# One pass over the weights for the last prompt tile and the sample tile

## The edit

The sample tile is prepared (`sample.pre`) before the third stage of the third prompt tile, and has buffers of its own for its activations. In the last prompt tile each input projection is followed by the same projection for the 16 samples, with the same weight piece, into a PSUM bank of its own, from which VectorE copies it to `z_s`. The sample tile's stages read `z_s`. Its first stage is cut into steps that stand between the steps of the last prompt tile's third stage, five to one. Its third stage uses the pieces that the last prompt tile left in the ring. The ring thus goes through the pieces four times, not five, and there is one buffer for temporaries fewer.

```diff
-NTMP = 12
+NTMP = 11
-ZIPK = 4
+ZIPK = 5
...
+    uT_s = sb([128, 8, NS], BF16, "uT_s")
+    mixT_s = sb([128, 16, NS], BF16, "mixT_s")
+    pT_s = sb([128, 2, NS], BF16, "pT_s")
+    z_s = sb([128, 40, NS], F32, "z_s")
+    b_zs = [Buf(f"zs{j}") for j in range(40)]
...
-    all_pieces = mk_pieces(False) * (SEQ // TN) + mk_pieces(True)
+    all_pieces = mk_pieces(False) * (SEQ // TN)
...
-            if self.is_sample:
-                self.sample_state()
-            elif self.is_first:
+            if self.is_first:
...
-        def inproj(self, ps, wsl):
+        def inproj(self, ps, wsl, j):
             N = self.N
             for kc in range(8):
                 P.add("pe", lambda e, kc=kc: e.matmul(ps.t[:, :N], lhsT=wsl.t[:, kc * 128:(kc + 1) * 128],
-                                                      rhs=uT[:, kc, :N], start=(kc == 0), stop=(kc == 7)),
-                      reads=[wsl.b, b_uT], writes=[ps.b])
+                                                      rhs=self.uT[:, kc, :N], start=(kc == 0), stop=(kc == 7)),
+                      reads=[wsl.b, self.b_uT], writes=[ps.b])
+            if self.comp is not None:
+                pz = psG.alloc()
+                for kc in range(8):
+                    P.add("pe", lambda e, kc=kc: e.matmul(pz.t[:, :NS], lhsT=wsl.t[:, kc * 128:(kc + 1) * 128],
+                                                          rhs=uT_s[:, kc, :], start=(kc == 0), stop=(kc == 7)),
+                          reads=[wsl.b, b_uT_s], writes=[pz.b])
+                P.add("dve", lambda e: e.tensor_copy(out=z_s[:, j, :], in_=pz.t[:, :NS]), reads=[pz.b], writes=[b_zs[j]])
+                psG.release(pz)
             release([wsl])
+
+        def zget(self, j):
+            if self.is_sample:
+                return Slot(z_s[:, j, :], b_zs[j], 64), False
+            w = use_piece(j)
+            ps = psG.alloc()
+            self.inproj(ps, w, j)
+            return ps, True
...
             def S0(c):
-                wbx = use_piece(24 + c)
-                ps = psG.alloc()
-                self.inproj(ps, wbx)
+                ps, o_bx = self.zget(24 + c)
...
-        def post_gen(self):
+        def post_gen(self, hold=False, pieces=None):
...
-            wout = [use_piece(40 + k) for k in range(16)]
-            wpg = [use_piece(56 + k) for k in range(8)]
-            wpe = [use_piece(64 + k) for k in range(2)]
+            if pieces is None:
+                wout = [use_piece(40 + k) for k in range(16)]
+                wpg = [use_piece(56 + k) for k in range(8)]
+                wpe = [use_piece(64 + k) for k in range(2)]
+            else:
+                wout, wpg, wpe = pieces
+            self.post_pieces = (wout, wpg, wpe)
...
-            for _ in T_.post_gen():
-                pass
-            for _ in nxt.ab_gen():
-                pass
-            nxt.a3(None)
-            for _ in nxt.post_gen():
+        if i == len(prompts) - 2:
+            sample.pre()
+        if last:
+            sample.sample_state()
+            pg = T_.post_gen(hold=True)
+            sg = sample.ab_gen()
+            pdone = sdone = False
+            while not (pdone and sdone):
+                if not pdone:
+                    try:
+                        next(pg)
+                    except StopIteration:
+                        pdone = True
+                for _ in range(ZIPK):
+                    if sdone:
+                        break
+                    try:
+                        next(sg)
+                    except StopIteration:
+                        sdone = True
+            sample.a3(None)
+            for _ in sample.post_gen(pieces=T_.post_pieces):
                 pass
```

More of the change, by code:

```diff
@@ L267, in build_nc @@
     b_pTs = [Buf("pT0"), Buf("pT1")]
+    uT_s = sb([128, 8, NS], BF16, "uT_s")
+    b_uT_s = Buf("uT_s")
+    mixT_s = sb([128, 16, NS], BF16, "mixT_s")
+    b_mix_s = [Buf(f"mixs{c}") for c in range(16)]
+    pT_s = sb([128, 2, NS], BF16, "pT_s")
+    b_pT_s = Buf("pT_s")
+    z_s = sb([128, 40, NS], F32, "z_s")
+    b_zs = [Buf(f"zs{j}") for j in range(40)]
     vbuf = sb([128, 8, 30 + TN], BF16, "vbuf")
@@ L482, in __init__ @@
             self.stride = NS if is_sample else 1
-            self.pT = pTs[idx % 2]
-            self.b_pT = b_pTs[idx % 2]
+            self.pT = pT_s if is_sample else pTs[idx % 2]
+            self.b_pT = b_pT_s if is_sample else b_pTs[idx % 2]
+            self.uT = uT_s if is_sample else uT
+            self.b_uT = b_uT_s if is_sample else b_uT
+            self.mixT = mixT_s if is_sample else mixT
+            self.b_mix = b_mix_s if is_sample else b_mix
+            self.comp = None
         def pre(self):
@@ L564, in pre_trans @@
                 P.add("dve", lambda e, pt=pt, kc=kc: e.tensor_scalar(
-                    out=uT[:, kc, :N], in0=pt.bf()[:, :N], scalar1=vcol(V_GN, kc), scalar2=None, op0=ALU.mult),
-                    reads=[pt.b, b_vecs], writes=[b_uT])
+                    out=self.uT[:, kc, :N], in0=pt.bf()[:, :N], scalar1=vcol(V_GN, kc), scalar2=None, op0=ALU.mult),
+                    reads=[pt.b, b_vecs], writes=[self.b_uT])
                 psG.release(pt)
@@ L630, in inproj, with zput @@
                 P.add("pe", lambda e, kc=kc: e.matmul(ps.t[:, :N], lhsT=wsl.t[:, kc * 128:(kc + 1) * 128],
-                                                      rhs=uT[:, kc, :N], start=(kc == 0), stop=(kc == 7)),
-                      reads=[wsl.b, b_uT], writes=[ps.b])
-            release([wsl])
+                                                      rhs=self.uT[:, kc, :N], start=(kc == 0), stop=(kc == 7)),
[8 more added lines that the diff above has]
+                psG.release(pz)
+            release([wsl])
+        def zget(self, j):
[5 more added lines that the diff above has]
+            return ps, True
+        def zput(self, ps, owned):
+            if owned:
+                psG.release(ps)
         def diag_load(self, c):
@@ L686, in A1 @@
             def A1(c):
[L687 to L691, removed]
+                ps_av, o_av = self.zget(c)
+                ps_ag, o_ag = self.zget(8 + c)
                 th = tp.alloc()
@@ L704, in A1 @@
                 tp.release(th)
-                psG.release(ps_av)
-                psG.release(ps_ag)
+                self.zput(ps_av, o_av)
+                self.zput(ps_ag, o_ag)
             def stats_mm(c, cv16, sq16):
@@ L787, in S0 @@
                           reads=[ps.b], writes=[b_stB])
-                psG.release(ps)
+                self.zput(ps, o_bx)
             def build_dB(c):
@@ L850, in S3 @@
             def S3(c):
-                wbg = use_piece(32 + c)
-                ps_bg = psG.alloc()
-                self.inproj(ps_bg, wbg)
+                ps_bg, o_bg = self.zget(32 + c)
                 thg = tp.alloc()
@@ L859, in S3 @@
                     reads=[thg.b, ps_bg.b], writes=[thg.b])
-                psG.release(ps_bg)
+                self.zput(ps_bg, o_bg)
                 st[c]["thg"] = thg
@@ L892, in S4 @@
                 P.add("dve", lambda e: e.scalar_tensor_tensor(
-                    out=mixT[:, 8 + c, :N], in0=hb_.t[:, :N], scalar=0.5, in1=thg.t[:, :N], op0=ALU.mult, op1=ALU.mult),
-                    reads=[hb_.b, thg.b], writes=[b_mix[8 + c]])
+                    out=self.mixT[:, 8 + c, :N], in0=hb_.t[:, :N], scalar=0.5, in1=thg.t[:, :N], op0=ALU.mult, op1=ALU.mult),
+                    reads=[hb_.b, thg.b], writes=[self.b_mix[8 + c]])
                 tp.release(hb_)
@@ L952, in a3 @@
             for c in range(8):
-                wgt = use_piece(16 + c)
-                ps_g = psG.alloc()
-                self.inproj(ps_g, wgt)
+                ps_g, o_g = self.zget(16 + c)
                 t = tpool.alloc()
@@ L976, in a3 @@
                     reads=[thg.b, ps_g.b], writes=[thg.b])
-                psG.release(ps_g)
+                self.zput(ps_g, o_g)
                 P.add("dve", lambda e, thl=thl, thg=thg, c=c: e.scalar_tensor_tensor(
-                    out=mixT[:, c, :N], in0=thl.t[:, :N], scalar=0.5, in1=thg.t[:, :N], op0=ALU.mult, op1=ALU.mult),
-                    reads=[thl.b, thg.b], writes=[b_mix[c]])
+                    out=self.mixT[:, c, :N], in0=thl.t[:, :N], scalar=0.5, in1=thg.t[:, :N], op0=ALU.mult, op1=ALU.mult),
+                    reads=[thl.b, thg.b], writes=[self.b_mix[c]])
                 tpool.release(thl)
                 tpool.release(thg)
-        def post_gen(self):
+        def post_gen(self, hold=False, pieces=None):
             subs, xd, yd = self.subs, self.xd, self.yd
             pT, b_pT = self.pT, self.b_pT
-            wout = [use_piece(40 + k) for k in range(16)]
-            wpg = [use_piece(56 + k) for k in range(8)]
-            wpe = [use_piece(64 + k) for k in range(2)]
+            mixT_, b_mix_ = self.mixT, self.b_mix
+            if pieces is None:
[5 more added lines that the diff above has]
+            self.post_pieces = (wout, wpg, wpe)
             nsub = len(subs)
```

(27 more changed lines are left out.)

## What the kernel has to compute

```python
u = _rmsnorm(h, g_norm)
z = u @ w_in                      # 1024 -> 5 groups of 1024
a_val, a_glu, a_gate, b_x, b_gate = split(z)
v = a_val * sigmoid(a_glu)
v, new_a = _causal_dwconv(v, buf_a, w_dw_a, b_dw_a)        # 31 taps
v = silu(_layernorm(v, ln_g, ln_b)) * silu(a_gate)
xb, new_b = _causal_dwconv(b_x, buf_b, w_conv_b, b_conv_b) # 4 taps
yb, h_last = _rglru(xb, h0, w_r, b_r, w_i, b_i, lam)       # h = a*h + b over the tokens
yb = yb * silu(b_gate)
h = h + concat([v, yb]) @ w_out
h = h + (p @ w_pe) * sigmoid(h @ w_pg)
y = _rmsnorm(h, g_final)
```

## The kernel as it stood

| what | value |
|---|---|
| time, median of 3 runs | 1168.88 us (1167.81 to 1170.94) |
| the profiled execution, slowest core | 1172.27 us, span 1170.7 us |
| spans of the 8 cores | 1156.2 to 1170.7 us |
| TensorE (PE) busy | 851.0 us, 73% of the span |
| VectorE (DVE) busy | 507.5 us, 43% |
| ScalarE (ACT) busy | 511.6 us, 44% |
| GpSimd (POOL) busy | 253.9 us, 22% |
| PE, DVE busy from 925 to 950 us (last prompt tile, first stage) | 22.25 us, 11.58 us of 25 |
| PE, DVE busy from 1025 to 1050 us (last prompt tile, third stage) | 24.89 us, 6.27 us of 25 |
| PE, DVE busy from 1090 to 1100 us (sample tile, first stage) | 0.74 us, 7.51 us of 10 |
| granted PE clock from 1070 to 1140 us | 0.50 |

### One profiled run, no edit

The page is one execution under the profiler, slowest core; times in us unless marked ns, Lnnn a source line. Parts: engine busy times, 40 slices in busy tenths (PEclk is TensorE's granted clock), DMA queues, the critical chain, the costliest instruction groups (busy, mean ns, idle before and its releaser), DMA issues.

```text
span 1170.7 us, 14468 instructions; the slowest of 8 cores (1156.2 to 1170.7 us)
## 1 busy us (share of the span) xinstructions
PE 851.0 (73%) x4118; PEld 390.6 (33%) x4190; DVE 507.5 (43%) x773; ACT 511.6 (44%) x810; POOL 253.9 (22%) x313
## 2 busy tenths in 40 slices
PE   0688489365978997839699997397798984696134
PEld 0333133122433443314234443143343431444111
DVE  2445365165333444462534434724444327334642
ACT  4453244431355557322465674224556452335231
POOL 6343353072001110340111102500101007000110
PEclk9988799686989999869999999699899997797557
DMA  6999966456365335320663353205633313636640
GB/s 149 211 219 212 288 161 145 124 101 170 85 227 171 142 133 162 98 90 9 244 208 128 128 203 99 90 1 198 214 142 142 130 43 105 198 107 208 213 131 2
DMA packets 72924, 170.62 MB, mean 146 GB/s; under 512 B 8495, under 2 KB 10815, under 8 KB 72801
## 3 DMA queue, kind: packets, MB, share of 16 engines
q1 hardware_dynamic: 63057, 151.88, 39.1%
q0 software_dynamic: 9792, 17.83, 10.6%
HBM read 153.28 MB, written 36.25 MB: 162 GB/s over the span
## 4 chain that ended last, share of the span: by engine, by line
PE 55%; DVE 14%; issue 9%; ACT 8%; DMA 8%; SPq 3%; POOL 2%; DVEq 0%; ACTq 0%; POOLq 0%
PE psg L630 16%; PE psg L752 16%; PE psg L1000 10%; PE psg L1037 5%; DMA ring<-w_in 3%; SPq L428 3%; DVE tmp L961 2%; PE psg L805 2%; DMA dscr<-diagA 2%; DVE tmp L974 2%; ACT tmp L965 1%; DVE row L1084 1%; DVE rstd_ln L950 1%; PE psg L1045 1%; DVE tmp L970 1%
## 5 line engine op out<-in xcount | busy, mean ns | idle before, releaser
L630 PE MATMUL psg<-uT,ring 128*128 128x512 bf16 (+1 forms) x1573 | 324.7, 358 | 32.8 <-DVE tmp L974 22.4
L752 PE MATMUL psg<-vbuf,diagA 128*128 128x512 bf16 x972 | 228.3, 391 | 28.4 <-DVE hb L536 27.1
L630 PEld LDWEIGHTS psg<-uT,ring 128*128 128x128 bf16 x1600 | 141.8, 103 | 206.6 <-issue 74.0
L752 PEld LDWEIGHTS psg<-vbuf,diagA 128*128 128x128 bf16 x992 | 98.7, 100 | 153.6 <-issue 42.8
L1000 PE MATMUL psg<-ring,mixT 128*128 128x512 bf16 (+1 forms) x528 | 126.9, 397 | 5.4 <-DVE tmp L961 2.0
L857 DVE SCALAR_TENSOR_TENSOR tmp<-tmp,psg 128x512 f32<-128x512 f32 (+1 forms) x40 | 23.4, 585 | 217.3 <-ACT tmp L855 106.4
L792 POOL TENSOR_TENSOR diagB<-identb,wcb_sb 128x512 bf16<-128x512 bf16 x40 | 45.6, 1151 | 293.8 <-PE psg L805 293.6
L885 POOL COPY hstate<-tmp 128x1 f32<-128x1 f32 x32 | 22.7, 710 | 397.3 <-DVE tmp L882 397.3
L1000 PEld LDWEIGHTS psg<-ring,mixT 128*128 128x128 bf16 (+1 forms) x544 | 54.2, 100 | 73.1 <-issue 16.4
L561 PE MATMUL psg<-identb,tmp 128*128 128x128 bf16 (+1 forms) x136 | 17.5, 284 | 76.8 <-DVE tmp L974 65.9
L1037 PE MATMUL psg<-ring,tmp 128*128 128x512 bf16 (+1 forms) x268 | 62.9, 386 | 11.4 <-ACT tmp L1025 5.7
(11 more groups left out here) (124 smaller groups left out, 1180.1 us busy)
## 6 DMA issues: line engine op xcount, KB each, us to landing
ring<-wscr SPq DMA_DIRECT2D x264, 256.0 KB, 5.7
diagA<-dscr SPq DMA_DIRECT2D x24, 992.0 KB, 5.8
wscr<-ring SPq DMA_DIRECT2D x66, 256.0 KB, 16.5
row<-x_p SPq DMA_DIRECT2D x32, 512.0 KB, 9.3
ring<-w_in POOLq DMA_DIRECT2D x40, 256.0 KB, 29.5
y_p<-row SPq DMA_DIRECT2D x16, 512.0 KB, 3.6
dscr<-diagA SPq DMA_DIRECT2D x8, 992.0 KB, 8.7
ring<-w_out POOLq DMA_DIRECT2D x16, 256.0 KB, 8.4
```

Source lines behind the costliest of these rows:

```text
L630: P.add("pe", lambda e, kc=kc: e.matmul(ps.t[:, :N], lhsT=wsl.t[:, kc * 128:(kc + 1) * 128], rhs=uT[:, kc, :N], start=(kc == 0), stop=(kc ...
L752: P.add("pe", lambda e, k=k: e.matmul(ps.t[:, :N], lhsT=dA[:, k, :], rhs=vbuf[:, c, k * stride:k * stride + N], start=(k == 0), stop=(k == ...
```

## Timing with the edit

The kernel now needs 0.91% more time.

The changed kernel takes 1179.81 us (median of 9 runs; the kernel before beside it 1169.02 us, median of 10): a ratio of 1.0091, 95% interval 1.0073 to 1.0109. The change makes the kernel 0.9% slower. Both sets hold some runs disturbed on one die, up to 1278.6 us; the ratio is taken without them.

A forecast was written before the change was run, and what follows sets the result against it. The prediction took latency to bound the kernel where the change acts, in chains across VectorE, ScalarE and GpSimd. Its terms, -66 + 18 + 10 + 6 + 4 + 3 - 6 = -31 us, gave 1138 us, 1120 to 1158 in 8 cases of 10.

The forecast's parts named there:

- the sample tile's first stage, 66 us, leaves the path: End of the span: moving this stage between the last prompt tile's third-stage steps takes 66 us off the path.
- the last prompt tile's third stage grows by 18 us: Last prompt tile: VectorE's some 32 us of moved work and TensorE's waits at some steps lengthen the third stage by 18 us.
- The prediction's way to the other side: In-order queues couple the chains: third stage grows 60 us, not 18; PSUM rotation costs 20, not 6; about 1194 us; slower 0.08.
- 14 us more for PSUM banks in the last tile: Last prompt tile, unfavourable case: waits in the rotation of six PSUM banks cost 20 us rather than 6.
- VectorE's quarter load: Last prompt tile's third stage: VectorE only a quarter busy while TensorE is nearly full.
- The shared projections: Last prompt tile's first two stages: 320 sample projections cost TensorE 10 us, 40 further PSUM banks and copies perhaps 6 us.
- Preparing the samples one tile earlier: Before the third tile's third stage: adds about 4 us.
- One temporary buffer fewer: Over all tiles: costs perhaps 3 us.
- The end was to be 6 us shorter: Sample tile's end: no projections in its second stage, no weights to wait for, 32 output matmuls perhaps faster: 6 us less.

## Afterwards

### Why the prediction was wrong

The change projects the sample tile together with the last prompt tile and interleaves the sample tile's first stage with the last prompt tile's third stage. The kernel got 0.9% slower (1179.81 against 1169.02 us; ratio 1.0091, 1.0073 to 1.0109); 31 us less had been forecast.

**The main cause: the interleaving overlaps nothing, because the sample tile's chain of waits stops the other engines' in-order queues.** The prediction said that the sample tile's first stage, 66 us, leaves the path, and that the last prompt tile's third stage grows by 18 us in return. This step failed. From the third stage's first matmul to the sample tile's LayerNorm, TensorE meets the same waits before and after: 17.3 us for the long convolution's sums became 17.2 us, 10.8 us ahead of the state's transposes became 12.1 us. The third stage on TensorE grew from 49.3 to 110.6 us, and the two stages together from 117.5 to 122.5 us. With the interleaving alone undone they took 117.3 us, and TensorE was idle for 56.7 us of it (core 1); interleaved it was idle for 56.7 us as well. So the interleaving hides none of the sample tile's waits and costs 5 us.

A tie here is an engine's queue that stands because its next instruction waits for another engine. That it is such ties and not the load was shown from both sides. No engine was busy for more than 54% of the stretch. With the sums' matmuls moved out of TensorE's way and nothing else, the 17.2 us came back as 20.2 us of waiting for a PSUM bank, since ScalarE, which frees it, stood in the same chain. With the chain's one ScalarE step put on VectorE as well, which adds work to VectorE and leaves the chain as long as it was (20.2 us, 20.5 us before the move), the two stages took 114.5 us; with the state's transposes behind the third stage, too, 106.5 us, and the kernel 1161.05 us, 0.7% faster than before. With no step moved to another engine and only the order of the steps changed, they took 112.3 us. The Trainium skill ("PSUM — Partial Sum Buffer", Engine vs sequencer instructions) calls the queues of ScalarE, VectorE and GpSimd strict FIFO and says that matmuls start in program order; the trace agrees, as the third stage's ready work stood for 20.2 us behind a wait that was not its own. The Trainium skill ("Perfetto Trace Analysis", Optimization Strategy) says that interleaving regimes whose most-contended engines differ may help; here it lost 5 us as first ordered, and won 10.8 us against one stage after the other once three steps were moved.

The runs show this cause for 16 of the 53 us by which the two stages missed their forecast of 69.5 us (117.5 less 66, plus 18). That the other 37 us have the same cause is argued from the waits on other engines that stay in the trace, such as 8.5 us on a PSUM bank that VectorE has not emptied; no run shows it.

**The prediction's way to the other side** was this mechanism: in-order queues couple the chains and the third stage grows by 60 us. It grew by 61.3 us. The rest of that way, 14 us more for PSUM banks in the last tile and a time of 1194 us, did not come. The mechanism was held for the unlikely case because VectorE's quarter load was read as room; the room was there, but a queue that waits at its head cannot use it.

**The 5 us that the interleaving costs are slower matmuls.** TensorE's idle time in the two stages is the same with the interleaving and without it (56.7 us), but its busy time is 65.8 us instead of 60.1 us. In a gap of 21 us TensorE had 2.5 us of work and a granted clock of 0.52, and the first matmuls behind it stood 0.43 us apart, later ones 0.22 us. Over the whole third stage the output and gate projections took 421 and 459 ns instead of 379 in the kernel before, 8.8 us in all. That the clock is the reason is read from the trace; no run gave it back alone.

**The shared projections** were expected to take time off the sample tile and to cost 16 us in the last prompt tile. Neither happened. With sharing but no interleaving, the sample tile's first stage took 65.5 us instead of 68.2 us: the 11 us of projections on TensorE had run beside the other engines' chain. And the last tile's first stage took 160.1 us instead of 160.6 us, though the projections take TensorE 8 us there. On core 1, TensorE's waits in this stage, summed over their lines, fell from 18.1 to 15.4 us, its clock rose from 0.93 to 0.96 and the long convolution's matmuls went from 395 to 387 ns. In addition 280 instead of 291 matmuls of the tile's own projections fell before the stage's end. So the 8 us were not simply added, as the prediction had them; that these four account for all of them is argued, not shown.

**The small terms.** Preparing the samples one tile earlier cost 4.1 us, 4 were forecast; the last tile got 3.3 us of it back between its LayerNorm and its third stage, which had been overlooked. One temporary buffer fewer cost nothing that shows (no earlier stage moved by over 0.6 us, 3 us forecast). The end was to be 6 us shorter, with the weights there and the clock higher: it took 40.3 instead of 39.8 us, as the last output projection waits for one channel group after another from the LayerNorm (4.2 us in seven waits) and its matmuls stayed at 499 ns (488 before).

### What to carry to other kernels

Before two stages are interleaved, the low busy share of an engine is not room as long as the steps that go in between end in a wait on another engine: in an in-order queue that wait holds everything behind it (here ready matmuls for 20.2 us). List for every inserted step which queues it stops and for how long, put its consumer at least one long step behind its producer, and keep a chain that hops between engines on one of them. When a named wait is taken away, look whether it comes back under another name, through a buffer that a third engine frees, and undo the interleaving alone to see whether it hides anything at all.

### What the runs showed of the hardware that was not expected

Eight matmuls of 16 columns, each with a weight load, behind eight of 512 columns, moved the next matmul by 0.20 us at full clock, 25 ns each; the profile's 0.35 us for the same eight includes a modelled end.

A single operation of some 0.3 us on ScalarE (the convolution's bias, eight times) held TensorE for 20.2 us in one wait, by way of the PSUM banks that ScalarE empties; with the same operation on VectorE the wait was 3.2 us ahead of the matmuls and 8.5 us behind them.
